# Expert gates of the dense part: one-hot rows as the stationary operand, 32 gate columns moving, no transposes and copies behind them

## The chip, the cores and the metric

One core of a Trainium2 chip runs the whole layer. The metric is the device time of one execution in microseconds (us), the median over several runs. Lower is better.

## The reference

One decoder layer on 256 tokens of width 2048, float32: two token mixers, then a PEER layer, which takes the last 1100 us or so. Only that layer is touched.

```python
def peer_ffn(h, w_peer_q, peer_keys, peer_u, peer_v):
    ...                                     # top 16 of 128 x 128 experts per token and head (8 heads)
    gate = jax.nn.softmax(top_s, axis=-1).astype(h.dtype)

    def block(args):
        hb, eb, gb = args
        u = peer_u[eb]                      # gathered rows
        act = jax.nn.gelu(jnp.einsum('bthkd,btd->bthk', u, hb), approximate=False)
        vv = peer_v[eb]
        return jnp.einsum('bthk,bthkd->btd', gb * act, vv)
```

## The kernel before, in words

An expert's number is a pair of keys (128 x 128). The kernel picks the 32 keys that are chosen most often. Experts on these keys ("dense") are not gathered: whole blocks of 128 rows are loaded, 1 MB each, 32 blocks of U and later 32 of V. All other picks are gathered by row: 16 units of 16 gathers for U and for V, 1 MB each, issued by GpSimd (POOL) with indirect DMAs, in one order, U and V in turn. U rows land in a ring of 5 places, V rows in a ring of 9.

- VectorE (DVE) multiplies each landed U tile with the activations, one "dot" of 2.3 us per gather, and then frees its place (`u_free`). After certain dots it does a piece of the gates' work: `after_dot(i)`, written out by number of dot.
- TensorE (PE) goes by periods: per period a group of four V tiles (line 2661: 32 matmuls in the profile, which free four V places), then `beside(period)`.
- ScalarE (ACT) makes GELUs, spreads numbers, and makes half of the one-hot rows.
- SyncE (SP) loads the dense blocks. Its first V block waits until all one-hot rows have been used (`hot_used`, since the one-hot rows lie where the V blocks will land).

The gates stage stands between the last dense U block and the first dense V block. It works on 16 chunks of 16 tokens, two chunks in each of the PE periods 28 to 35. For a token, `hot` is a 128 x 128 matrix (128 picks by 128 keys, one-hot in each row) and `hot_gate` is 128 x 32 (picks by the 32 dense keys, with the gate as value). Their product, contracted over the picks, is 32 x 128 gates of that token. Per chunk:

1. DVE `gates_of(c)`, lines 2006 and 2008, makes `hot_gate` in one of two buffers. It first waits until chunk c-2 has been used. It comes after dot 132 + 2c.
2. `hot` comes in pieces of 8 tokens, a ring of four: the even ones from ACT (`hot_of`, lines 1400 and 1404), the odd ones from DVE (`odd_hot_of`, line 2018), after dot 134 + 2c.
3. PE `dense_gates(c)`, line 2595: 16 matmuls, `hot_gate` stationary (32 columns), `hot` moving (128 columns). Four neighbours go to the four column groups of the array. Each matmul of float32 is two in the profile, so a chunk shows 32.
4. ACT `copy_gates(c)`, line 1412, copies the 128 x 512 result out of PSUM.
5. PE `turn_gates(c)`, line 2606 by the helper at line 2177, transposes it back to PSUM with 4 transposes, 8 records in the profile.
6. DVE `weigh_dense(c)`, line 2032, multiplies the dense activations with it, three instructions. Even chunks after dot 137 + 2c, odd ones after dot 136 + 2c.

At dot 149 DVE also merges the first half's sums (`merge_first`), and PE's group at the start of the ninth unit waits for the weighing of chunk 7.

Of the kernel before, what the change touches and what calls it, by code (L numbers as in the profile page):

```python
# [5 lines left out]
ALU = mybir.AluOpType  # L6
ACT = mybir.ActivationFunctionType
# [7 lines left out]
P = 128  # L15
BANK = 512
# [8 lines left out]
DENSE = 32  # L25
# [6 lines left out]
HOT = 8  # L32
HOT_RING = 4
CHUNK = 16
LANES = P // DENSE
NEG = -1.0e30
FAR = 3.0e38
TAKEN = -3.4e38
# [35 lines left out]
def hybrid_block(nc, x, g_norm1, w_in, g_cq, g_ckv, w_uq, w_ukv, g_qn, g_kn, w_iq, w_o_attn,  # L74
# [309 lines left out]
    with ExitStack() as ctx:  # L384
        def sem(name):
            return ctx.enter_context(nc.semaphore(name))
# [108 lines left out]
        hot_squared = sem("hot_squared")  # L495
        hot_made = sem("hot_made")
        hot_used = sem("hot_used")
        gates_copied = sem("gates_copied")
        gates_turned = sem("gates_turned")
        a_ready = sem("a_ready")  # L500
        dense_used = sem("dense_used")

# [137 lines left out]

        assert u_before(PICKS_AT + 1) == DENSE and v_halves(58) == v_halves(4 * UNITS)

        def gate_bank(c, turned=False):

            return ((small, pair_d) if c < CHUNKS // 2 else (A, B))[turned][:, c % 2, :]

        def spread(u):
            for n in range(4):
# [349 lines left out]
        def _(act):  # L998
# [405 lines left out]
                act.activation(hot[:, j % HOT_RING, :, :], hot[:, j % HOT_RING, :, :], ACT.Relu, scale=-1.0,  # L1404
                               bias=iota_k[:, 1:2]).then_inc(hot_ready, 1)

            def copy_gates(c):

                act.wait_ge(hot_used, HOTS * (c + 1))
                if c >= 2:  # L1410
                    act.wait_ge(gates_turned, c - 1)
                act.activation(u_t[:, c % 2, :], gate_bank(c), ACT.Copy).then_inc(gates_copied, 1)

            def hots(period):

                first = (period - CHUNKS_AT) * CHUNKS_EACH
                if 0 <= first < CHUNKS:
                    for c in range(first, first + CHUNKS_EACH):
                        hot_of(HOTS * c)
                    for c in range(first, first + CHUNKS_EACH):  # L1420
                        copy_gates(c)

            for g in range(4):
                lanes = slice(g * GROUP, (g + 1) * GROUP)
# [23 lines left out]
        def _(dve):  # L1448
# [574 lines left out]
            def weigh_dense(c):  # L2023

                if c == 0:
                    dve.wait_ge(d_taken, DENSE)
                dve.wait_ge(gates_turned, c + 1)
                tokens = slice(CHUNK * c, CHUNK * (c + 1))
                gates = gate_bank(c, True)[:, 0:CHUNK * DENSE].rearrange("p (t b) -> p b t", b=DENSE)
                for a, first in dense_parts:  # L2030
                    some = a[:, :, tokens]
                    dve.tensor_tensor(some, some, gates[:, first:first + a.shape[1], :], ALU.mult).then_inc(a_ready, 1)

            def after_dot(i):

# [107 lines left out]
        def _(pe):  # L2143
# [32 lines left out]
            def transpose_to(out, in_, n=P):  # L2176
                return pe.transpose(out, in_, ident[0:n, 0:n])  # L2177
# [401 lines left out]
            def dense_gates(c):  # L2579

                if c == 0:
                    pe.wait_ge(d_taken, DENSE)
                    pe.wait_ge(picks_back, 2)
                if c == CHUNKS // 2:
                    pe.wait_ge(merged, 2)
                if c >= 2:
                    pe.wait_ge(gates_copied, c - 1)
                pe.wait_ge(hot_gated, c + 1)
                o = gate_bank(c)
                for j in range(HOTS * c, HOTS * (c + 1)):  # L2590
                    pe.wait_ge(hot_made if j % 2 else hot_ready, j // 2 + 1)
                    for i in range(HOT):
                        n = (HOT * j + i) % CHUNK
                        g, to = n % LANES, n // LANES * NK
                        ins = pe.matmul(o[g * DENSE:(g + 1) * DENSE, to:to + NK], hot_gate[:, c % 2, n, :],
                                        hot[:, j % HOT_RING, i, :], start=True, stop=True)
                    ins.then_inc(hot_used, 1)

            def turn_gates(c):

                pe.wait_ge(gates_copied, c + 1)
                if c >= 2:
                    pe.wait_ge(a_ready, len(dense_parts) * (c - 1))
                o = gate_bank(c, True)
                for i in range(CHUNK // LANES):
                    ins = transpose_to(o[:, i * P:(i + 1) * P], u_t[:, c % 2, i * P:(i + 1) * P])
                ins.then_inc(gates_turned, 1)

            def dense_sums(i, t):

# [12 lines left out]
            def beside(period):  # L2623

                if period == 0:
                    favor_sums(3)
                    pe.wait_ge(h2_ready, NT)
                    for r in range(KC // 2):
                        turn_h2(r)
                    pe.wait_ge(h2_copied, KC // 2)  # L2630
                if period == PICKS_AT:
                    turn_picks()
                    pe.wait_ge(picks_back, 2)
                for b in dense_u(period):
                    dense_dots(b)
                for c in range(CHUNKS_EACH * (period - CHUNKS_AT), CHUNKS_EACH * (period - CHUNKS_AT + 1)):
                    if 0 <= c < CHUNKS:
                        dense_gates(c)
                for c in range(CHUNKS_EACH * (period - CHUNKS_AT), CHUNKS_EACH * (period - CHUNKS_AT + 1)):
                    if 0 <= c < CHUNKS:  # L2640
                        turn_gates(c)
                for n in v_halves(period):
                    dense_sums(n // NT, n % NT)

# [52 lines left out]
```

## Time and profile before

| what | value |
|---|---|
| median of 3 runs | 2489.79 us (2489.43 to 2491.03) |
| the profiled execution | 2496.67 us, its span 2495.0 us |
| busy share of the span | PE 87%, DVE 68%, ACT 41%, POOL 36% |
| granted TensorE clock, mean | 0.938 |
| HBM traffic | 844.56 MB |

Times in the rows are from the span's start. An engine's row lists its idle time before it in brackets and what ended it. PE are matmuls and PEld the loads of their stationary operand, which overlap with matmuls. Idle time of an engine that is not the bottleneck costs nothing; so what matters for a stage is which wait ends last.

### The profile page before, as it was taken

The page shows a single profiled execution, that of the slowest core. Times are in us where ns is not written, and L with a number is a line of the kernel's source. Part 1 is how long each engine was busy: PE and PEld are TensorE (multiplying, and loading weights), DVE is VectorE, ACT ScalarE, POOL GpSimd, SP SyncE. Part 2 cuts the span into 40 slices and gives each one's busy share as a digit, 9 for nine tenths or more (in the row PEclk, how much of TensorE's full clock was granted, in tenths as well). Part 3 has the DMA queues.
Part 4 walks back from the last instruction along what each step waited for, and adds up shares of the span by engine and source line. Part 5 has one row for each costly group of instructions (what it writes and reads, how often), then busy time and mean ns, then how long its engine had stood idle before and what let it go on. Part 6 is the DMA issues. An engine that isn't in the chain of part 4 may idle for free.

```text
span 2495.0 us, 37360 instructions
## 1 busy us (share of the span) xinstructions
PE 2177.5 (87%) x13055; PEld 1638.1 (66%) x13055; DVE 1699.0 (68%) x2694; ACT 1012.6 (41%) x2033; POOL 903.0 (36%) x633
## 2 busy tenths in 40 slices
PE   7999999999999999999995677887887567887876
PEld 6899889989989989987894345555554232332321
DVE  6888737767767767676677877676677974555442
ACT  5465545545545545444444224343336641111000
POOL 1400010010010010022015677565667886765653
PEclk9999999999999999999998789998988778998988
DMA  6444456665665665656678999899999899999997
GB/s 193 126 152 151 152 171 199 195 195 171 191 201 162 194 207 159 194 184 223 208 244 306 344 403 378 339 412 368 384 386 352 320 349 409 401 397 406 410 397 274
DMA packets 221252, 680.53 MB, mean 273 GB/s; under 512 B 40278, under 2 KB 75470, under 8 KB 165326
## 3 DMA queue, kind: packets, MB, share of 16 engines
q0 software_dynamic: 75584, 383.91, 39.5%
q1 hardware_dynamic: 145056, 294.92, 35.9%
q8 instruction: 64, 1.05, 0.2%
q14 instruction: 52, 0.43, 0.1%
q10 hardware_dynamic: 496, 0.23, 0.0%
HBM read 840.30 MB, written 4.26 MB: 338 GB/s over the span
## 4 chain that ended last, share of the span: by engine, by line
PE 56%; DMA 18%; DVE 9%; issue 7%; ACT 5%; POOL 4%; POOLq 0%; DVEq 0%; ACTq 0%; SPq 0%
DMA u_slots<-in_peer_u_dram,eid 9%; DMA v_slots<-in_peer_v_dram,v_eid 6%; PE pair_d L2561 4%; PE accB L2167 4%; PE accB L2168 4%; PE accB L2169 4%; PE accA L2159 3%; PE accA L2161 3%; PE accA L2160 3%; DVE u_slots L1939 3%; PE accA L2167 2%; PE accA L2169 2%; PE accA L2168 2%; PE accB L2159 2%; PE accB L2160 2%
## 5 line engine op out<-in xcount | busy, mean ns | idle before, releaser
L1456 DVE TENSOR_TENSOR w_lo<-w_raw,w_hi 128x1024 fp32r<-128x1024 f32 (+1 forms) x409 | 506.0, 1247 | 285.2 <-ACT w_hi L1006 283.1
L1939 DVE CUSTOM_DVE_ANT_0 u_slots<-u_slots,h 128x2048 f32<-128x2048 f32 x214 | 487.9, 2288 | 260.3 <-DMA u_slots<-in_peer_u_dram,eid 259.8
L1006 ACT ACTIVATE w_hi<-w_raw 128x1024 fp32r<-128x1024 f32 (+1 forms) x420 | 442.1, 1056 | 444.1 <-PE accB L2169 124.5
L926 POOL DMA_INDIRECT u_slots<-in_peer_u_dram,eid x214 | 315.1, 1473 | 303.6 <-DVE dots L1939 189.5
L953 POOL DMA_INDIRECT v_slots<-in_peer_v_dram,v_eid x208 | 325.4, 1565 | 124.2 <-issue 73.1
L2561 PE MATMUL pair_d<-h_t,u_t 128*128 128x256 f32 x1024 | 250.5, 394 | 30.0 <-ACT u_t L1372 30.0
L2561 PEld LDWEIGHTS pair_d<-h_t,u_t 128*128 128x128 f32 x1024 | 193.7, 197 | 61.4 <-ACT u_t L1372 37.6
L889 POOL TENSOR_TENSOR y_ch<-y_ch 128x512 f32<-128x512 f32 x8 | 11.0, 1378 | 550.9 <-ACT y_ch L1254 550.9
L1350 ACT ACTIVATE gelu_s<-dots 32x4 f32<-32x4 f32 x256 | 52.9, 207 | 386.9 <-DVE dots L1939 384.0
L1372 ACT ACTIVATE u_t<-small 128x512 f32<-128x512 f32 x128 | 72.9, 596 | 244.5 <-PE small L2177 244.1
L2661 PE MATMUL accA<-v_slots,weight 128*32 128x512 f32 x448 | 83.1, 786 | 93.1 <-DMA v_slots<-in_peer_v_dram,v_eid 45.6
L2159 PE MATMUL accB<-act_hi,w_hi 128*128 128x256 f32 x512 | 145.1, 283 | 1.9 <-ACT ya L1198 1.1
L2159 PE MATMUL accA<-act_hi,w_hi 128*128 128x256 f32 x512 | 146.3, 286 | 0.0
L2160 PE MATMUL accB<-act_lo,w_hi 128*128 128x256 f32 x512 | 144.8, 283 | 0.0
L2161 PE MATMUL accA<-act_hi,w_lo 128*128 128x256 f32 x512 | 144.8, 283 | 0.0
L2161 PE MATMUL accB<-act_hi,w_lo 128*128 128x256 f32 x512 | 144.8, 283 | 0.0
L2160 PE MATMUL accA<-act_lo,w_hi 128*128 128x256 f32 x512 | 144.8, 283 | 0.0
L2661 PE MATMUL small<-v_slots,weight 128*32 128x512 f32 x384 | 88.1, 799 | 65.0 <-DMA v_slots<-in_peer_v_dram,v_eid 55.6
L2167 PE MATMUL accB<-w_hi,act_hi 128*128 128x512 f32 (+1 forms) x352 | 138.0, 392 | 0.0
L2168 PE MATMUL accB<-w_lo,act_hi 128*128 128x512 f32 (+1 forms) x352 | 135.8, 386 | 0.0
L2169 PE MATMUL accB<-w_hi,act_lo 128*128 128x512 f32 (+1 forms) x352 | 135.7, 385 | 0.0
L2661 PEld LDWEIGHTS accA<-v_slots,weight 128*32 128x32 f32 x448 | 16.9, 130 | 130.4 <-issue 130.4
(505 smaller groups left out, 5338.9 us busy)
## 6 DMA issues: line engine op xcount, KB each, us to landing
w_raw<-in_w_in_dram SPq DMA_DIRECT2D x168, 512.0 KB, 3.6
w_raw<-in_w_in_dram SPq DMA_DIRECT2D x128, 256.0 KB, 3.1
w_raw<-in_w_o_ssm_dram SPq DMA_DIRECT2D x64, 512.0 KB, 4.6
dense_raw<-in_peer_u_dram SPq DMA_DIRECT2D x32, 1024.0 KB, 8.9
dense_raw<-in_peer_v_dram SPq DMA_DIRECT2D x32, 1024.0 KB, 8.8
w_raw<-in_w_o_attn_dram SPq DMA_DIRECT2D x32, 512.0 KB, 3.8
w_raw<-in_w_out_dram SPq DMA_DIRECT2D x32, 512.0 KB, 4.3
w_raw<-in_w_peer_q_dram SPq DMA_DIRECT2D x32, 512.0 KB, 4.7
```

Source lines behind the costliest of these rows:

```text
L926: pool.indirect_dma_start(u_slot(n), None, peer_u[0], bass.IndirectOffsetOnAxis(ap=eid[:, u, k:k + 1], axis=0), bounds_check=EXPERTS - 1, ...
L953: pool.indirect_dma_start(v_slot(n), None, peer_v[0], bass.IndirectOffsetOnAxis(ap=v_eid[:, u, m // 4, m % 4:m % 4 + 1], axis=0), bounds_c ...
L1006: act.activation(w_hi[:, slot, :, 0:w], w_raw[:, slot, :, 0:w], ACT.Copy).then_inc(hi_split, 1)
L1456: dve.tensor_tensor(w_lo[:, slot, :, 0:w], w_raw[:, slot, :, 0:w], w_hi[:, slot, :, 0:w].bitcast(F32), ALU.subtract).then_inc(lo_split, 1)
L1939: dve.tensor_tensor_reduce(slot, slot, h2[:, u // PH, :], DOT_SCALE, 0.0, ALU.mult, ALU.add, dots[:, u % 2, k:k + 1]).then_inc(u_free, 1)
L2159: pe.matmul(o, wh, ah, start=start and c % 2 == 0, stop=False, skip_group_check=True)
L2160: pe.matmul(o, wh, al, start=False, stop=False, skip_group_check=True)
L2161: ins = pe.matmul(o, wl, ah, start=False, stop=stop, skip_group_check=True)
L2167: pe.matmul(o, ah, wh, start=start, stop=False)
L2168: pe.matmul(o, ah, wl, start=False, stop=False)
L2169: ins = pe.matmul(o, al, wh, start=False, stop=stop)
L2561: ins = pe.matmul(pair_d[:, 0, b % 2 * T:(b % 2 + 1) * T], u_t[:, n % 2, i * P:(i + 1) * P], h2_t[:, kc, :], start=kc == 0, stop=kc == KC - 1)
```

## The change

The operands of the gates' matmul change places: `hot` (128 columns) is stationary and `hot_gate` (32 columns) moves. The result of a token is 128 keys by 32, which is how the weighing reads it, so steps 4 and 5 go. A piece of 8 tokens fills one PSUM bank (8 x 32 x 4 bytes of 2 KB); a chunk takes the same-named pair of banks (`small` for even chunks and `pair_d` for odd ones in the first half, `A` and `B` in the second). DVE's weighing now waits for the matmuls themselves, and PE waits for the weighing of chunk c-2 where it waited for its copy.

```diff
-        def gate_bank(c, turned=False):
-            return ((small, pair_d) if c < CHUNKS // 2 else (A, B))[turned][:, c % 2, :]
+        def gate_banks(c):
+            return ((small, pair_d) if c < CHUNKS // 2 else (A, B))[c % 2]
...
-            def copy_gates(c):
-                act.wait_ge(hot_used, HOTS * (c + 1))
-                if c >= 2:
-                    act.wait_ge(gates_turned, c - 1)
-                act.activation(u_t[:, c % 2, :], gate_bank(c), ACT.Copy).then_inc(gates_copied, 1)
...
                     for c in range(first, first + CHUNKS_EACH):
                         hot_of(HOTS * c)
-                    for c in range(first, first + CHUNKS_EACH):
-                        copy_gates(c)
...
-                dve.wait_ge(gates_turned, c + 1)
+                dve.wait_ge(hot_used, HOTS * (c + 1))
                 tokens = slice(CHUNK * c, CHUNK * (c + 1))
-                gates = gate_bank(c, True)[:, 0:CHUNK * DENSE].rearrange("p (t b) -> p b t", b=DENSE)
+                gates = gate_banks(c)[:, :, 0:HOT * DENSE].rearrange("p j (t b) -> p b j t", b=DENSE)
                 for a, first in dense_parts:
-                    some = a[:, :, tokens]
-                    dve.tensor_tensor(some, some, gates[:, first:first + a.shape[1], :], ALU.mult).then_inc(a_ready, 1)
+                    some = a[:, :, tokens].rearrange("p b (j t) -> p b j t", j=HOTS)
+                    dve.tensor_tensor(some, some, gates[:, first:first + a.shape[1], :, :], ALU.mult).then_inc(a_ready, 1)
...
                 if c >= 2:
-                    pe.wait_ge(gates_copied, c - 1)
+                    pe.wait_ge(a_ready, len(dense_parts) * (c - 1))
...
-                        g, to = n % LANES, n // LANES * NK
-                        ins = pe.matmul(o[g * DENSE:(g + 1) * DENSE, to:to + NK], hot_gate[:, c % 2, n, :],
-                                        hot[:, j % HOT_RING, i, :], start=True, stop=True)
+                        ins = pe.matmul(gate_banks(c)[:, j % HOTS, i * DENSE:(i + 1) * DENSE],
+                                        hot[:, j % HOT_RING, i, :], hot_gate[:, c % 2, n, :], start=True, stop=True)
                     ins.then_inc(hot_used, 1)
-
-            def turn_gates(c):
-                pe.wait_ge(gates_copied, c + 1)
-                if c >= 2:
-                    pe.wait_ge(a_ready, len(dense_parts) * (c - 1))
-                o = gate_bank(c, True)
-                for i in range(CHUNK // LANES):
-                    ins = transpose_to(o[:, i * P:(i + 1) * P], u_t[:, c % 2, i * P:(i + 1) * P])
-                ins.then_inc(gates_turned, 1)
```

How PE's instructions stand around the first two chunks (period 28) and the V group behind them, before:

```order
L2661 MATMUL accB<-v_slots,weight 32x512 x8
L2595 MATMUL small<-hot,hot_gate 32x128 x32
L2177 MATMUL pair_d<-ident,u_t 128x128 x8
L2661 MATMUL accA<-v_slots,weight 32x512 x3
L2661 MATMUL accA<-v_more,weight 32x512
```

and after (line 2661 is now 2636, line 2595 is 2583):

```order
L2636 MATMUL accB<-v_slots,weight 32x512 x8
L2583 MATMUL small<-hot_gate,hot 128x32 x16
L2583 MATMUL pair_d<-hot_gate,hot 128x32 x16
L2636 MATMUL accA<-v_slots,weight 32x512 x3
L2636 MATMUL accA<-v_more,weight 32x512
```

The shape is columns of the stationary operand by columns moved. The 32 matmuls of the two chunks stay where they were, with 128 columns to load and 32 to move in place of 32 and 128, and the 8 transposes behind them are gone.

ACT in the periods of chunks 4 and 5 and of chunks 6 and 7 (`hot` are the one-hot rows, `gm_s` and `gelu_s` belong to a unit's GELU), before:

```order
L1400 ACTIVATE hot<-iota_k,pick_t 128x128 x8
L1404 ACTIVATE hot<-hot,iota_k 128x1024
L1412 ACTIVATE u_t<-small 128x512 x2
L1341 ACTIVATE gm_s<-gate_m 32x4 x16
L1350 ACTIVATE gelu_s<-dots 32x4 x16
L1299 ACTIVATE v_eid<-eid 32x4 x8
```

and after:

```order
L1399 ACTIVATE hot<-iota_k,pick_t 128x128 x8
L1403 ACTIVATE hot<-hot,iota_k 128x1024
L1340 ACTIVATE gm_s<-gate_m 32x4 x16
L1349 ACTIVATE gelu_s<-dots 32x4 x16
L1298 ACTIVATE v_eid<-eid 32x4 x8
```

The two copies between the one-hot rows and the GELU, which wait for PE, are gone; the GELU's pieces follow the one-hot rows directly.

## Rows read from the trace of the kernel before

**Rows 1.** Busy time by stretch: us, engines with (instructions), PEclk, DMA share, GB/s:
```profile
core 0: us, PE busy (x) PEld busy (x) DVE busy (x) ACT busy (x) POOL busy (x), PEclk, DMA share, GB/s
1909.00:1912.00 3.00, 1.93 (x32) 1.51 (x32) 0.59 (x1) 2.97 (x10) 2.09 (x4) 0.55 1.02 421
1912.00:1916.00 4.00, 3.06 (x37) 2.15 (x38) 3.97 (x4) 2.09 (x4) 0.96 (x1) 0.50 1.01 420
1916.00:1920.00 4.00, 4.00 (x37) 1.33 (x35) 3.88 (x9) 3.90 (x15) 2.96 (x1) 0.98 0.80 332
1979.00:1983.00 4.00, 1.77 (x56) 1.29 (x52) 2.64 (x4) 0.60 (x1) 2.29 (x4) 1.00 0.97 369
1917.00:2031.00 114.00, 62.88 (x720) 30.94 (x712) 108.56 (x142) 73.11 (x222) 97.62 (x52) 0.72 0.89 319
2040.00:2420.00 380.00, 312.37 (x1144) 119.29 (x1144) 192.35 (x174) 33.07 (x160) 246.12 (x169) 0.92 1.00 405
```

**Rows 2.** SyncE's queue, waits from 1850 us on: total, times, longest:
```profile
SPq L779 <- PE accA L2595: 129.3, 1, 129.3
```

**Rows 3.** POOL in order of time: start, duration, instruction, [idle before <-releaser]:
```profile
1917.04 3.09 POOL L926 DMA_INDIRECT u_slots<-in_peer_u_dram,eid  x1 [4.08 <-DVE dots L1939]
1928.05 1.03 POOL L953 DMA_INDIRECT v_slots<-in_peer_v_dram,v_eid  x1 [0.30 <-issue]
...
1986.25 2.63 POOL L926 DMA_INDIRECT u_slots<-in_peer_u_dram,eid  x1 [0.30 <-issue]
```

**Rows 4.** DVE in order of time, in the gates stage:
```profile
1911.41 0.69 DVE L2006 TENSOR_TENSOR hot_gate<-pick_t,favor_f 128x512 f32<-128x512 f32 x1 [4.50 <-PE small L2595]
...
1960.05 0.69 DVE L2006 TENSOR_TENSOR hot_gate<-pick_t,favor_f 128x512 f32<-128x512 f32 x1 [1.62 <-PE small L2595]
...
1965.44 0.42 DVE L2032 TENSOR_TENSOR dense_head<-dense_head,pair_d 128x256 f32<-128x256 f32 x1 [0.64 <-PE pair_d L2177]
...
1980.33 0.69 DVE L2006 TENSOR_TENSOR hot_gate<-pick_t,favor_f 128x512 f32<-128x512 f32 x1 [1.99 <-PE accA L2595]
...
1982.80 2.28 DVE L1939 CUSTOM_DVE_ANT_0 u_slots<-u_slots,h 128x2048 f32<-128x2048 f32 x1
...
2027.09 1.22 DVE L2018 TENSOR_TENSOR hot<-pick_t,iota_n 128x1024 f32<-128x1024 f32 x1
...
2032.39 0.42 DVE L2032 TENSOR_TENSOR dense_head<-dense_head,accB 128x256 f32<-128x256 f32 x1 [1.87 <-PE accB L2177]
```

**Rows 5.** PE in order of time: the gates' matmuls:
```profile
1909.42 1.93 PE L2595 MATMUL small<-hot,hot_gate 128*32 128x128 f32 x32 [4.16 <-ACT hot L1404]
...
1979.20 1.50 PE L2595 MATMUL accA<-hot,hot_gate 128*32 128x128 f32 x48
...
2029.42 1.94 PE L2595 MATMUL accA<-hot,hot_gate 128*32 128x128 f32 x32 [1.59 <-ACT hot L1404]
```

**Rows 6.** Loads of a stationary operand of 128 columns (PEld), at full clock:
```profile
402.32 0.90 PEld L2177 LDWEIGHTS small<-ident,x_ch 128*128 128x128 f32 x8
...
430.88 0.65 PEld L2427 LDWEIGHTS small<-ones,y_ch 128*128 128x128 f32 x4
```

**Rows 7.** The matmuls of the second of them, and transposes at the lower clock:
```profile
431.11 0.51 PE L2427 MATMUL small<-ones,y_ch 128*128 128x1 f32 x4
...
1945.75 1.97 PE L2177 MATMUL pair_d<-ident,u_t 128*128 128x128 f32 x8
```

**Rows 8.** ACT, the copies in the second half as a group (busy, mean ns | idle before):
```profile
L1412 ACT ACTIVATE u_t<-accA 128x512 f32<-128x512 f32 x8 | 4.7, 592 | 27.3 <-PE accA L2595 27.3
```

**Rows 9.** ACT in order of time, before the second of the two GELUs:
```profile
2014.64 0.60 ACT L1412 ACTIVATE u_t<-accA 128x512 f32<-128x512 f32 x1 [7.21 <-PE accA L2595]
...
2022.12 2.45 ACT L1400 ACTIVATE hot<-iota_k,pick_t 128x128 f32<-128x128 f32 x8
```

More of the change, by code:

```diff
@@ L34 @@
 CHUNK = 16
-LANES = P // DENSE
 NEG = -1.0e30
@@ L497, in hybrid_block @@
         hot_used = sem("hot_used")
-        gates_copied = sem("gates_copied")
-        gates_turned = sem("gates_turned")
         a_ready = sem("a_ready")
@@ L641, in hybrid_block @@
         assert u_before(PICKS_AT + 1) == DENSE and v_halves(58) == v_halves(4 * UNITS)
-        def gate_bank(c, turned=False):
-            return ((small, pair_d) if c < CHUNKS // 2 else (A, B))[turned][:, c % 2, :]
+        def gate_banks(c):
+            return ((small, pair_d) if c < CHUNKS // 2 else (A, B))[c % 2]
+        assert HOT * DENSE <= BANK and CHUNK == 2 * HOT
         def spread(u):
@@ L2586, in dense_gates @@
                 if c >= 2:
-                    pe.wait_ge(gates_copied, c - 1)
+                    pe.wait_ge(a_ready, len(dense_parts) * (c - 1))
                 pe.wait_ge(hot_gated, c + 1)
-                o = gate_bank(c)
                 for j in range(HOTS * c, HOTS * (c + 1)):
@@ L2638, in beside @@
                         dense_gates(c)
-                for c in range(CHUNKS_EACH * (period - CHUNKS_AT), CHUNKS_EACH * (period - CHUNKS_AT + 1)):
-                    if 0 <= c < CHUNKS:
-                        turn_gates(c)
                 for n in v_halves(period):
```

## The prediction

> **What bounds the kernel now.** I read the busy time by stretch first, then the waits of each queue, then the engines one by one in order of time. From 2040 to 2420 us the DMA engines are at a share of 1.00 and 405 GB/s; in the gates stage, 1917 to 2031, they are at 0.89 and 319 GB/s [rows 1]. The stage's length matters in two ways. The first dense V block may be loaded only when the last one-hot row has been used: SyncE waits 129.3 us for that [rows 2]. And the gathers, which go on through the stage, set how much is left for the full stretch behind it. Everything after the stage is bytes over bandwidth, so a stage that ends x later with the gathers on time costs only 0.11x (the share that DMA was idle), and gathers that come x later cost 0.89x.
>
> What paces the gathers in the stage is POOL, which issues them. Before 1917.04 it stood 4.08 us until DVE had done the dot that frees a U place [rows 3]. From there to 2031 it is busy 97.62 us with 52 gathers, each after a fixed gap of 0.30, which makes 113.2 of 114 us [rows 1, 3]: it waits for practically nobody, so it never makes up what it loses at 1917. DVE is the second in line: 108.56 of 114 us busy, ahead of POOL by some us. PE is not a bound (62.88 us), ACT neither (73.11) [rows 1].
>
> DVE's idle time in the stage is five stalls, all for PE: 4.50 us at 1911.41 (`gates_of(2)` waits until chunk 0 is used), 1.62 at 1960.05 (the same for chunk 6), 0.64 at 1965.44 (a transpose), 1.99 at 1980.33 (chunk 8), 1.87 at 2032.39 (the transposes of chunk 14) [rows 4]. The first is the one that POOL's 4.08 us come from: the dot that POOL waits for stands behind that `gates_of(2)` on DVE.
>
> **What a chunk costs on PE, before and after.** Before: 32 records of 32 stationary columns, in four column groups side by side, 1.93 us at the lower clock at 1909.42, and 48 of them in 1.50 us at full clock at 1979.20, so about 1.1 for 32 [rows 5]. After: 32 loads of 128 columns, one after another. The trace shows such loads at full clock: 8 in 0.90 us, 0.112 each, with 128 columns moving [rows 6]. With one column moving, 4 matmuls take 0.51 us, 0.13 each, and their loads 0.16 each [rows 6, 7]. So the load sets the pace and fewer moved columns don't help: 32 columns moving cost what 128 and 1 cost, and I take 0.112, which makes 3.6 us a chunk. At the lower clock 8 transposes take 1.97 us, 0.246 each with the first one's latency [rows 7]; I take 0.22, or 7.0 us a chunk. So a chunk's gates go from 1.1 to 3.6 us at full clock and from 1.9 to 7.0 at the lower one. What goes is 8 records of transposes per chunk (0.9 or 2.0 us), which leaves PE with 1.6 us more per chunk at full clock, 3.1 at the lower one: 26 to 50 us over 16 chunks, in a stage in which it is idle for 51 us.
>
> The Trainium skill, "TensorEngine Tiling (Array Packing)", "When to Use Tiling", gives a rule against this change: where the moving side has 32 columns, swap the operands and use 4x column tiling, which is the kernel before. The rows agree with it. "TensorE: Matmul & The Clock Gate", "Back-to-back issue gap", lists 1 to 64 moved columns at about 60 cycles, 25 ns at full clock, when no load counts; by that alone a chunk would cost 0.8 us and the swap would be free. The one-column matmuls at 0.13 us speak against reading it so.
>
> **Part by part.**
> - First stall. PE begins chunk 0 at 1909.42, when ACT's one-hot rows are there; this doesn't change. Before, DVE went on at 1911.41, 2.0 us later. The clock stands at 0.55 and 0.50 until 1916 and at 0.98 from there [rows 1], after PE had idled 4.16 us [rows 5]. Ends: 3.6 us at full clock (DVE +1.6), 7.0 at the lower one (+5.0). Since PE now works without the pause it had, I take half of the loads at each level: 16 x 0.22 + 16 x 0.112 = 5.3 us, DVE +3.3. POOL stands at this very point, so its gathers come 3.3 us later too.
> - ACT's 16 copies at 0.59 us go, and with them its waits for PE (27.3 us for the second eight) [rows 8]. Off the path, but the GELU pieces and one-hot rows behind them move: the copy at 2014.64 waited 7.21 us and the next one-hot rows began at 2022.12 [rows 9]. They come some 7 us earlier, in the period of chunks 6 and 7 too.
> - Stall at 1960.05. ACT is earlier but PE is not: its V group and then 3.6 to 7.0 us for chunk 6. The stall of 1.62 becomes 0.3 to 3.7, in DVE's shifted time. I take no change.
> - Stall at 1965.44, 0.64 us, goes with the transposes.
> - Stall at 1980.33. PE comes from the V group that waits for the weighing of chunk 7, at full clock [rows 1]; chunk 8 takes 3.6 in place of 1.1: DVE +2.5 (+5 at the lower clock). POOL is 1.2 us behind DVE's dot here (dot 1982.80 to 1985.09, the gather for its place at 1986.25) [rows 3, 4], so of the DVE total since 1917 of -0.64 + 2.5 it takes 0.7.
> - PE's new wait for the weighing of chunk c-2, and behind it V groups: that weighing stands on DVE before the odd one-hot rows on which the pair of chunks ends anyway, so it delays nothing. V places: the group that begins in this stretch frees places by 1920.2, and the gather that takes the first one starts at 1928.05 [rows 3], 7.9 us of slack against 3 to 5 us that PE is late. Cost nothing; if the cover goes, POOL loses the difference.
> - The three weighing instructions per chunk read 2 x 8 tokens over two banks where they read 16 in one, same elements: 0, at most 0.05 us each, 2 us on DVE, which is ahead of POOL.
> - End of the stage. The last odd one-hot rows are made by 2028.3 [rows 4], then PE took until 2031.36 since ACT's came at 2029.3 [rows 5]. Now ACT's are early and PE needs 8 tokens, 1.8 to 3.5 us. With DVE 3.3 - 0.64 + 2.5 = 5.1 us late: 2033.4 + 2.6 = 2036.0, the first V block 4.6 us later. DVE's 1.87 at 2032.39 goes, behind everything.
>
> **The sum.** Gathers 3.3 + 0.7 = 4.0 us later, x 0.89 = 3.6; the V blocks 4.6 us later, x 0.11 = 0.5. Together +4.1 us. On the profiled execution that is 2496.7 to 2500.8; the median of the runs shown is 6.9 below it, so 2489.8 + 4.1 = 2493.9. Ends: 1.6 x 0.89 with the V blocks 1 us later gives +1.5; 5.0 + 3.5 for POOL and 9 for the V blocks give 7.6 + 1.0 = +8.6.
>
> **Rivals.**
> 1. The stage is stretched in full (slower by more than 0.2%). Mechanism: PE comes back to each pair of chunks after an idle stretch and so at the lower clock; chunk 0 takes 7.0, chunks 6 and 8 hold DVE by another 3.7 and 5, and POOL, with 1.2 us of slack at 1986, follows. It decides when the clock stays at 0.5 for most of a chunk. For it: the mean clock of 0.72 in the stage [rows 1]. Against: more matmul time should raise it. Price: 5.0 + 2.1 - 0.64 + 5 - 1.2 = 10.3 us of POOL at most, of which I take 8: 7.1 + 1 = +8, 2498.
> 2. The swap is nearly free and the stage gets shorter (faster). Mechanism: 32 moved columns go at the issue rate, 0.8 us a chunk; the place is 1909.42, chunk 0, DVE goes on 1.2 us earlier, and so does POOL, which passes it on; 1.62 and 0.64 at chunk 6 go as well, and the last chunk ends 2 us earlier. It decides as soon as a load costs under 0.06 us. Price: -1.2 x 0.89 - 4 x 0.11 = -1.5, 2488.3. Loads of 128 columns at 0.112 are in every row, so this is unlikely. A gain from elsewhere (ACT's earlier GELUs and the missing transposes let V groups free places sooner) ends at about the same time, since V places have slack already.
> 3. It is hidden: DMA's queue at 1912 to 1916 is full (1.01) [rows 1], a backlog that feeds the engines through a longer stall, and POOL then catches up while DVE stands. Price: the 0.5 of the V blocks, 2490.3. Against: the share is 0.80 at 1916 to 1920 already, and POOL has no idle time to catch up in.
>
> **Chances.** Forecast (first stall passes through) 0.5, rival 1 0.27, rival 2 0.06, rival 3 0.17. What a measurement tells from no change is about 0.2%, 5.0 us. The forecast at +4.1 lies under that bound, with a third of its own chance above it: slower 0.27 x 0.85 + 0.5 x 0.35 = 0.40; faster 0.05; same 0.55. The forecast's own range is 2491.3 to 2496.5; the range with the rivals is 2488.5 to 2499.0.
>
> **What would show it.** The row of chunk 0's matmuls at about 1909 lasts 3.6 to 7.0 us; loads of 128 columns come every 0.11 us at full clock. DVE's wait at `gates_of(2)` grows from 4.50 to about 7.8, POOL's wait there from 4.08 to about 7.4, and POOL has no other. The first V block is issued near 2036, and the DMA share before it falls below 0.89. Wrong would be: a pace of loads under 0.08 us; POOL waiting for V places; stalls of DVE over 3 us at many chunks; or an end that moves while gathers in the stage don't.

## The result, and the profile after

The changed kernel takes 2496.47 us (median of 12 runs, 2493.87 to 2501.35), the kernel before 2489.84 us (12 runs, 2488.40 to 2492.01). By the medians it is slower by 6.6 us. The ratio, taken over the rounds, is 1.0029 with a 95% interval of 1.0020 to 1.0038, which is 7.2 us [5.0, 9.5] and so just beyond what this measurement can tell from no change. The forecast was +4.1 us; the result lies at the upper edge of its own range (2496.5) and inside the range with the rivals. "No change" had the larger chance of the three, and that was not what came. In the later comparisons the kernel before scattered more (2485 to 2501), so their intervals are wider.

The profiled execution took 2501.13 us (span 2499.5; before: 2496.67 and 2495.0).

Busy time by stretch of the changed kernel, columns as in [rows 1]. The last three stretches of the stage are counted from its start, the first of the gates' matmuls (1907.63 here, 1909.42 before):
```profile
1904.00:1907.60 3.60, 0.00 (x0) 0.00 (x0) 0.65 (x2) 3.57 (x10) 2.99 (x3) 1.00 1.00 403
1907.60:1908.00 0.40, 0.37 (x4) 0.40 (x4) 0.00 (x0) 0.40 (x3) 0.40 (x1) 1.00 1.10 430
1908.00:1909.00 1.00, 1.00 (x7) 1.00 (x7) 0.00 (x0) 1.00 (x5) 0.69 (x2) 0.50 0.94 385
1909.00:1912.00 3.00, 3.00 (x16) 3.00 (x16) 0.00 (x0) 2.90 (x9) 1.38 (x2) 0.50 1.00 415
1912.00:1916.00 4.00, 4.00 (x20) 4.00 (x21) 1.61 (x3) 3.91 (x13) 0.00 (x0) 0.50 1.00 416
1916.00:1920.00 4.00, 4.00 (x21) 4.00 (x20) 4.00 (x7) 2.65 (x9) 0.01 (x1) 0.50 0.36 150
1917.00:2031.00 114.00, 101.99 (x650) 70.43 (x649) 105.96 (x142) 65.90 (x213) 86.83 (x52) 0.70 0.85 302
1908.00:2028.00 120.00, 107.99 (x667) 77.06 (x670) 105.67 (x141) 73.61 (x236) 86.29 (x53) 0.67 0.85 309
2028.00:2048.00 20.00, 16.40 (x108) 10.71 (x101) 16.20 (x21) 0.50 (x3) 17.79 (x8) 0.83 0.86 308
1908.00:2048.00 140.00, 124.39 (x771) 87.77 (x771) 121.87 (x161) 74.11 (x238) 104.07 (x61) 0.70 0.85 308
```

The same for the kernel before, of which only the stage itself was shown:
```profile
2029.00:2049.00 20.00, 14.76 (x85) 7.15 (x86) 11.45 (x15) 4.53 (x19) 16.65 (x12) 0.75 0.94 369
1909.00:2049.00 140.00, 82.05 (x845) 40.79 (x846) 123.96 (x162) 82.89 (x256) 115.32 (x67) 0.72 0.91 332
```

Three things are to be seen. DMA still runs full until 1916, on what had been issued before, and then falls to a share of 0.36 (0.80 in [rows 1]): this is the hole that the longer first stall makes. In the 140 us from the start of the stage the chip moves 308 GB/s where it moved 332. And PE's clock in 1916 to 1920 is 0.50, where it was 0.98 in [rows 1]. The first three rows say when it fell: it was still granted in full (1.00) while PE stood idle from 1904.0 to 1907.6 and for the first 0.4 us of chunk 0, and is 0.50 from 1908.0 on.

PE in order of time, the gates' matmuls of chunks 0, 1, 2 and 8 and the last ones (answering to [rows 5]):
```profile
1907.63 6.68 PE L2583 MATMUL small<-hot_gate,hot 128*128 128x32 f32 x32 [4.16 <-ACT hot L1403]
1914.13 7.01 PE L2583 MATMUL pair_d<-hot_gate,hot 128*128 128x32 f32 x32
1926.60 3.76 PE L2583 MATMUL small<-hot_gate,hot 128*128 128x32 f32 x32
...
1981.38 3.76 PE L2583 MATMUL accA<-hot_gate,hot 128*128 128x32 f32 x32
...
2032.23 5.15 PE L2583 MATMUL accB<-hot_gate,hot 128*128 128x32 f32 x32
```

Load pace: 3.76 / 32 = 0.117 us at full clock and 7.01 / 32 = 0.219 at the lower one, as forecast (0.112 and 0.22). But chunk 0 takes 6.68 us, not 5.3: from 1908.0 the clock stays at the lower level, 1.2 GHz, to the end of chunk 1, though PE is busy without a gap.

DVE in order of time: the two stalls that grew (answering to [rows 4]), a weighing, and two dots during which POOL issues its next gather:
```profile
1914.35 0.69 DVE L1996 TENSOR_TENSOR hot_gate<-pick_t,favor_f 128x512 f32<-128x512 f32 x1 [9.70 <-PE small L2583]
1919.04 0.41 DVE L2022 TENSOR_TENSOR dense_head<-dense_head,small 128x256 f32<-128x256 f32 x1
...
1919.77 2.28 DVE L1929 CUSTOM_DVE_ANT_0 u_slots<-u_slots,h 128x2048 f32<-128x2048 f32 x1
...
1962.78 0.68 DVE L1996 TENSOR_TENSOR hot_gate<-pick_t,favor_f 128x512 f32<-128x512 f32 x1
...
1985.18 0.69 DVE L1996 TENSOR_TENSOR hot_gate<-pick_t,favor_f 128x512 f32<-128x512 f32 x1 [4.83 <-PE accA L2583]
...
1990.59 2.28 DVE L1929 CUSTOM_DVE_ANT_0 u_slots<-u_slots,h 128x2048 f32<-128x2048 f32 x1
...
2032.70 1.22 DVE L2008 TENSOR_TENSOR hot<-pick_t,iota_n 128x1024 f32<-128x1024 f32 x1
```

DVE goes on 6.7 us after chunk 0's start (1914.35 - 1907.63), where it was 2.0 in [rows 4, 5]; its last one-hot rows begin 125.1 us after that start, where it was 117.7 (2027.09 - 1909.42).

POOL in order of time (answering to [rows 3]):
```profile
1908.40 0.99 POOL L925 DMA_INDIRECT u_late<-in_peer_u_dram,eid  x1 [0.31 <-issue]
1909.69 0.99 POOL L952 DMA_INDIRECT v_slots<-in_peer_v_dram,v_eid  x1 [0.30 <-issue]
1919.99 2.93 POOL L925 DMA_INDIRECT u_slots<-in_peer_u_dram,eid  x1 [9.30 <-DVE dots L1929]
...
1979.00 2.20 POOL L925 DMA_INDIRECT u_late<-in_peer_u_dram,eid  x1 [2.78 <-DVE dots L1929]
1982.35 0.99 POOL L952 DMA_INDIRECT v_more<-in_peer_v_dram,v_eid  x1 [1.15 <-PE pair_d L2636]
...
1990.81 2.92 POOL L925 DMA_INDIRECT u_slots<-in_peer_u_dram,eid  x1 [4.88 <-DVE dots L1929]
...
2033.94 3.04 POOL L925 DMA_INDIRECT u_slots<-in_peer_u_dram,eid  x1 [0.30 <-issue]
```

The last row is the 169th gather of U. In the kernel before the same gather starts here:
```profile
2031.68 0.99 POOL L926 DMA_INDIRECT u_slots<-in_peer_u_dram,eid  x1 [0.30 <-issue]
```

Counted from the start of the stage that is 126.3 us against 122.3: 4.0 us later. The gather at 1990.81 answers to the one at 1986.25 in [rows 3]: 83.2 us against 76.8, 6.4 us later.

SyncE's queue, the wait before the first V block (answering to [rows 2]):
```profile
SPq L778 <- PE accB L2583: 137.1, 1, 137.1
```

It is 7.8 us longer than in [rows 2]. The last gates' matmuls end 129.8 us after the stage began (2032.23 + 5.15 - 1907.63), before 121.9.

### The profile page after: what moved, and what is told of

It reads as the page before. It is cut to its first block, busy times and chain, and to the rows that moved or that the text cites. A ratio compares the mean times of both kernels' runs of the same rounds, so it can differ in the third digit from the quotient of the medians.

```text
span 2499.5 us, 37188 instructions
## 1 busy us (share of the span) xinstructions
PE 2228.0 (89%) x12991; PEld 1688.0 (68%) x12991; DVE 1699.6 (68%) x2694; ACT 1004.8 (40%) x2017; POOL 909.6 (36%) x633
## 4 chain that ended last, share of the span: by engine, by line
PE 56%; DMA 22%; DVE 8%; issue 6%; POOL 4%; ACT 3%; POOLq 0%; DVEq 0%; ACTq 0%; SPq 0%
DMA u_slots<-in_peer_u_dram,eid 13%; DMA v_slots<-in_peer_v_dram,v_eid 5%; PE accB L2157 4%; PE accB L2158 4%; PE accB L2159 4%; PE pair_d L2551 4%; PE accA L2149 3%; PE accA L2151 3%; PE accA L2150 3%; DVE u_slots L1929 2%; PE accB L2149 2%; PE accB L2151 2%; PE accB L2150 2%; PE accA L2157 2%; PE accA L2159 2%
## 5 line engine op out<-in xcount | busy, mean ns | idle before, releaser
L952 POOL DMA_INDIRECT v_slots<-in_peer_v_dram,v_eid x208 | 332.7, 1600 | 118.1 <-issue 72.4
L2636 PE MATMUL accA<-v_slots,weight 128*32 128x512 f32 x448 | 88.9, 828 | 99.1 <-DMA v_slots<-in_peer_v_dram,v_eid 57.1
```

Source lines behind the costliest of these rows:

```text
L952: pool.indirect_dma_start(v_slot(n), None, peer_v[0], bass.IndirectOffsetOnAxis(ap=v_eid[:, u, m // 4, m % 4:m % 4 + 1], axis=0), bounds_c ...
```

## The experiments

The theory: the time follows the bytes that are moved in the stage. They fall because chunk 0's loads hold DVE, and DVE holds POOL, and because the first V block comes later. Rival A: PE's added work costs as such, wherever it stands. Rival B: the loads cost this much only because the clock is low at chunk 0, after PE's idle stretch. Rival C: only the gathers count, and the V block's start is free.

**Chunk 0's gates four times, in the kernel before** (`b_delay0`), and the same edit with `c == 4` (`b_delay4`).
```
-                    for i in range(HOT):
+                    for i in [*range(HOT)] * (4 if c == 0 else 1):
```


> The kernel before, with the matmuls of chunk 0 done four times over (96 records more, same result). PE is then 4 to 5 us later with chunk 0 and with nothing else. Theory 1 (a stall at this place passes to the gathers nearly in full): VectorE's wait grows from 4.5 to about 9 us, GpSimd's with it, time +3.5 to +4.5 us, ratio 1.0015 to 1.0018. Rival C (the DMA queue hides it): +0 to +1 us, ratio 1.000.

> The same on the kernel before at chunk 4 in place of chunk 0: equal work added to TensorE (96 records) where VectorE arrives 4.4 us after the chunk is used. Theory 1: VectorE waits 0 to 1 us there and GpSimd has slack, +0 to +0.5 us, ratio 1.000. Rival A (added TensorE work costs wherever it lies): the same as the delay at chunk 0, +3.5 to +4.5 us, ratio 1.0015 to 1.0018.

Measured: 2493.49 us for chunk 0 (ratio 1.0008 [1.0000, 1.0017], +2.0 us) and 2490.75 for chunk 4 (0.9997 [0.9987, 1.0008]), against 2491.89. Of the kernel with chunk 0 four times, PE's row and POOL's first one behind its wait:
```profile
1908.49 5.80 PE L2595 MATMUL small<-hot,hot_gate 128*32 128x128 f32 x144 [4.16 <-ACT hot L1404]
...
1919.55 2.93 POOL L926 DMA_INDIRECT u_slots<-in_peer_u_dram,eid  x1 [7.94 <-DVE dots L1939]
```

POOL waits 7.94 us where it waited 4.08, and 321 GB/s are moved in the 140 us. (The row holds 144 records: the 128 of chunk 0 and the first half of chunk 1.) The same extra work four chunks later changes no stall and no time. Rival A promised 3.5 to 4.5 us there too, and the interval of `b_delay4` ends at 2.0: it falls, and it matters who stands behind PE at that place. The expected +3.5 to +4.5 us for chunk 0 didn't come in full: 3.9 us more of POOL's wait cost some 2.0 us [0, 4.2]. My price of 0.89 for each (3.4) lies inside that interval, so it is not refuted.

**The changed kernel with loads of 32 columns** (`a_load32`). Only the first 32 of the 128 keys are loaded and computed; the gates of the other 96 are left out.
```
-  ins = pe.matmul(gate_banks(c)[:, j % HOTS, ...], hot[:, j % HOT_RING, i, :], ...)
+  ins = pe.matmul(gate_banks(c)[0:DENSE, j % HOTS, ...], hot[:, j % HOT_RING, i, 0:DENSE], ...)
```


> The changed kernel in which each gates matmul loads only 32 of the 128 columns of the one-hot rows and writes 32 partitions; the rest of the gates is left out and stale. Waits, banks, weighing and the missing copies are those of the changed kernel. Theory 1 (the load of 128 columns makes chunk 0 take 6.7 us and holds VectorE): a chunk takes 32 x about 0.06 at the lower clock, 2 us or less, VectorE's waits return to 4.5 and 2 us or less, 2488 to 2490 us, ratio 0.999. Rival B (the weighing's two banks, the new wait, the moved GELUs): still 2495 to 2497, ratio 1.002 to 1.003.

Measured: 2486.34 against 2491.89 us, ratio 0.9978 [0.9969, 0.9988], 5.5 us faster than the kernel before, and more than the 0.999 that was expected. Its PE rows of chunk 0 and of one at full clock, and POOL's wait:
```profile
1904.92 1.88 PE L2583 MATMUL small<-hot_gate,hot 128*32 128x32 f32 x32 [4.16 <-ACT hot L1403]
...
1912.47 2.92 POOL L925 DMA_INDIRECT u_slots<-in_peer_u_dram,eid  x1 [4.08 <-DVE dots L1929]
...
1933.28 1.18 PE L2583 MATMUL small<-hot_gate,hot 128*32 128x32 f32 x32
```

By stretch, from its stage's start:
```profile
1905.00:2025.00 120.00, 61.06 (x748) 31.90 (x752) 115.62 (x153) 73.89 (x239) 99.47 (x56) 0.70 0.92 332
2025.00:2045.00 20.00, 14.60 (x52) 5.39 (x44) 10.09 (x12) 0.00 (x0) 16.65 (x12) 0.93 1.01 417
1905.00:2045.00 140.00, 75.66 (x792) 37.29 (x792) 125.71 (x164) 73.89 (x239) 116.11 (x67) 0.73 0.93 344
```

This splits the change in two. Without transposes and copies, and with loads as cheap as before, it gives 5.5 us. The loads of 128 columns cost about 12.7 us (1.0029 / 0.9978, from two comparisons, so give or take 3), which makes them the cause of the loss. My sum gave the removed parts next to nothing. A chunk takes 1.88 us here at the lower clock, with one column group and 32 columns moving, as it took 1.93 with four groups side by side and 128 moving [rows 5]. No run has a narrow load with 128 columns moving in one group, so what share the four groups had in the price before is not shown. The Trainium skill, "TensorEngine Tiling (Array Packing)", "When to Use Tiling", advises swapping operands and tiling by columns where the moving side is this narrow. The rows agree that leaving that form costs; they don't separate its narrow load from its column groups.

**More buffers for the gates** (`a_ring4`): `hot_gate` for four chunks in place of two, so `gates_of(2)` needn't wait for chunk 0.
```
-                hg = hot_gate[:, k % 2, :, :]
+                hg = gates_in(k)     # (hot_gate, hot_gate2)[k % 4 // 2][:, k % 2]
...
-                if k >= 2:
-                    dve.wait_ge(hot_used, HOTS * (k - 1))
+                if k == 2:
+                    dve.wait_ge(ut_used, U_TURNS * DENSE)
+                if k >= 4:
+                    dve.wait_ge(hot_used, HOTS * (k - 3))
```


> The changed kernel with four buffers of gates (hot_gate) in place of two, so that VectorE makes the gates of chunk c without waiting for chunk c-2; TensorE's matmuls are as in the changed kernel. Theory 1 (the time is lost because VectorE waits 9.7 us at chunk 0 and 4.8 us at chunk 8, and the gathers of GpSimd behind it): these waits at gates_of go, also the 4.5 us that the kernel before had, some of it returns one or two dots later at the ring of one-hot rows; gathers come 7 to 9 us earlier than in the changed kernel: 2488 to 2490 us, ratio to before 0.998 to 1.000. Rival A (TensorE's own longer work delays the V groups or the first V block, whatever VectorE does): no change against the changed kernel, 2496, ratio 1.003. Rival B (the weighing over two banks or the new wait costs it): ratio 1.003 as well.

Measured: 2492.25 against 2491.89; the ratio over the rounds is 1.0011 [1.0002, 1.0020], 2.7 us. That is less than the changed kernel's 1.0029, but not the 0.998 to 1.000 that was expected. DVE's rows show where the stall went:
```profile
1915.90 0.42 DVE L2030 TENSOR_TENSOR dense_head<-dense_head,small 128x256 f32<-128x256 f32 x1 [4.94 <-PE small L2591]
...
1922.65 0.42 DVE L2030 TENSOR_TENSOR dense_head<-dense_head,pair_d 128x256 f32<-128x256 f32 x1 [1.26 <-PE pair_d L2591]
```

The stall at `gates_of(2)` is gone and comes back in part at the weighing of the same chunk, one dot further on. That dot (1908.66, before the stall) frees a U place, so POOL has gathers to issue meanwhile: it waits 2.81 us for DVE in place of 9.30, though a second wait of 4.13 us follows at 1926.54, for which the profile names no releaser. Over the 140 us 326 GB/s are moved. Chunks 0 and 1 take 7.01 us each here, no less than in the changed kernel, and the gates still end sooner, 123.6 us after their start in place of 129.8. So a part of the loss hangs on DVE's waits at `gates_of` and not on PE's longer work as such; the intervals don't say how large a part.

**The changed kernel again** (`after_again`), **and with PE kept busy ahead of chunk 0** (`a_fill`).
```
+                if c == 0:
+                    for _ in range(5):
+                        pe.matmul(small[:, 0, :], ident[:, :], <512 columns of weight>, start=True, stop=True)
```


> The changed kernel once more, as the reference for its variants on the same chip: 6 to 7 us over before, ratio 1.0029.

> The changed kernel with five float32 matmuls of 512 columns, whose result nobody reads, in the 4.2 us in which TensorE idles ahead of chunk 0. Theory 1 with the clock (chunk 0 takes 6.7 us because TensorE comes out of an idle stretch at 1.2 GHz, and every microsecond of that is VectorE's): the granted clock stays at full level into chunk 0, it takes 3.6 us and VectorE waits 6 to 7 us in place of 9.7, data left at 140 us after the stage's start falls by about 1 MB: 2.5 to 3 us less than the changed kernel, ratio 1.0015 to 1.002. Rival (the loads themselves, with so few moved columns, keep the clock low whatever ran before): chunk 0 still takes 6 us or more, no change.

Measured, against 2490.51: again 2498.33 (1.0026 [1.0011, 1.0041]), filled 2497.23 (1.0021 [1.0010, 1.0032]); the two can't be told apart, where 2.5 to 3 us less were expected. Of the filled kernel, four stretches and PE's rows:
```profile
1900.00:1909.00 9.00, 9.00 (x54) 3.97 (x53) 5.29 (x5) 8.66 (x32) 7.51 (x5) 1.00 0.98 373
1910.00:1911.00 1.00, 1.00 (x12) 1.00 (x11) 0.00 (x0) 1.00 (x1) 0.69 (x2) 1.00 1.00 418
1911.00:1912.00 1.00, 1.00 (x7) 1.00 (x7) 0.00 (x0) 0.94 (x5) 0.32 (x1) 0.51 0.99 410
1912.00:1916.00 4.00, 4.00 (x20) 4.00 (x20) 3.94 (x4) 3.90 (x14) 0.00 (x0) 0.50 1.00 414
```
```profile
1907.94 4.06 PE L2587 MATMUL small<-hot_gate,hot 128*128 128x32 f32 x32
1911.81 7.01 PE L2587 MATMUL pair_d<-hot_gate,hot 128*128 128x32 f32 x32
```

With the gap filled, PE has full clock (1.00) until about 1911, 3 us into the loads, and takes 4.06 us for chunk 0; POOL waits 6.35 us in place of 9.30. Then the clock falls to 0.50 while PE is busy all the time, and chunk 1 takes 7.01. So both readings of the clock are right in part. The idle stretch ahead decides when it falls: in the changed kernel that was 0.4 us into chunk 0. But filling the gap doesn't prevent the fall, which comes during the loads themselves. Rival B is right in that the clock sets chunk 0's length. It is not the whole cause: with full clock at chunk 0 the kernel is still slower than before (1.0021 [1.0010, 1.0032]). What the filled gap gains, if anything, is lost in the intervals.

**The first V block held until the 169th U place is free, in the kernel before** (`b_latev`).
```
             sp.wait_ge(hot_used, CHUNKS * HOTS)
+            sp.wait_ge(u_free, 169)
```


> The kernel before, in which the first dense V block is requested only after dot 168, some 13 us later than the last gates allow; the gathers are not touched. It prices a late first V block by itself. The recorded sum took 0.11 of each us: +1.5 us, ratio 1.0006. By bandwidth (about 319 GB/s with gathers alone against 405 with V blocks beside them) it is 0.21 to 0.25 of each us: +2.8 to +3.3 us, ratio 1.0012; at 140 us after the stage's start 1.1 MB more are left than in before. If V groups behind it on TensorE hold up the gathers too, more.

Measured: ratio 1.0016 [1.0003, 1.0028], 4.0 us. The gathers start where they started (the 169th of U 122.3 us after the stage began), and the first V block comes 10.0 us later than before, not 13 as expected (139.3 against the 129.3 of [rows 2]). SyncE's wait, and by stretch:
```profile
SPq L796 <- DVE dots L1940: 139.3, 1, 139.3
...
1908.00:2028.00 120.00, 66.93 (x760) 33.56 (x760) 112.84 (x148) 78.33 (x238) 98.89 (x55) 0.71 0.91 325
2028.00:2048.00 20.00, 6.95 (x72) 3.66 (x72) 11.83 (x16) 4.26 (x18) 16.95 (x11) 0.67 0.88 318
```

Nothing differs in the first 120 us (325 GB/s in both kernels); in the next 20 it is 318 where the kernel before moves 369. 51 GB/s over 20 us are 1.0 MB, at 405 GB/s 2.5 us, or 0.25 for each us that the V block is late. That lies inside the interval, as does the forecast's price (0.11 x 10.0 = 1.1): against 0.11 speak the bytes, not the time. Rival C falls: the V block's start is not free.

**Chunk 0 alone with 32-column loads** (`a_l32_c0`), **and chunks 8 to 15 alone** (`a_l32_8on`), both in the changed kernel. In these chunks the gates of 96 of the 128 keys are left out.
```
+                        cols = DENSE if c == 0 else P        # the other: c >= 8
+                        ins = pe.matmul(gate_banks(c)[0:cols, ...], hot[:, j % HOT_RING, i, 0:cols], ...)
```


> The changed kernel in which the matmuls of chunk 0 alone load 32 of the 128 columns (96 keys of these 16 tokens are left out). It prices the 128-column loads at the place of the largest stall. Theory 1: VectorE's wait there falls from 9.5 to 4.5 us, the data left at 140 us after the stage's start from 174.7 MB by 1.2 to 1.5, and the time by 3 to 3.7 us against the changed kernel: ratio to before 1.0013. Rival (the cost lies in the second half of the stage and at its end): under 1 us, ratio 1.0025.

> The changed kernel in which the matmuls of chunks 8 to 15 load 32 of the 128 columns (96 keys of the second 128 tokens are left out). Theory 1: the wait at chunk 8 falls from 4.8 to 2 us and the gates end some 5 us earlier against the stage's start (129.7 to about 124), of which the gathers give 2 us and the V blocks 1: data left at 140 us 1.2 to 1.5 MB less, 3 to 4 us under the changed kernel, ratio 1.0013. Rival (all comes from chunk 0, the rest is covered by the slack of GpSimd): under 1 us, ratio 1.0025.

Measured, against 2490.03: 1.0014 [1.0004, 1.0025] and 1.0023 [1.0012, 1.0033]. With chunk 0 cheap, POOL's first wait is the 4.08 us of before, yet DVE still stands 4.79 us at chunk 8, and the gates end 126.5 us after their start. POOL also has a wait that it had in neither kernel, 2.77 us for V places that PE frees late (`accB`), just behind chunk 1's full-length loads. The ratio is what the theory gave, about half of the loss. With chunks 8 to 15 cheap, DVE's wait at chunk 8 falls to 2.12 us, POOL's 4.88 us there is gone, and the gates end after 123.7 us, all as the theory has it; but the ratio isn't (1.0013 was expected), and lies nearer to its rival's 1.0025. The intervals of the two kernels overlap, so the split between the early and the late chunks is not settled by them.

**Without DVE's gate stalls, in the kernel before** (`b_ring4w`): four buffers as above, and the weighing of chunks 0 and 1 two dots later.
```
+                if n in (2, 3):
+                    weigh_dense(n - 2)
-                if n >= 0 and n % 4 < 2 and ...
+                if n >= 4 and n % 4 < 2 and ...
```


> The kernel before with four buffers of gates in place of two and the weighing of chunks 0 and 1 two dots later. Nothing else changes. Theory 1 (what VectorE waits at chunk 0 passes to the gathers, and the stage's end to the V blocks): VectorE's 4.5, 1.6 and 2.0 us at gates_of go, some 1 to 3 us come back at the weighing, the gates end 3 to 5 us earlier, 0.8 to 1.2 MB less are left at 140 us: 2 to 3 us faster than before, ratio 0.9988 to 0.9992. Rival (GpSimd paces the gathers and loses nothing at chunk 0): within 1 us of before, ratio 1.000.

Measured: 2491.80 against 2490.51, 1.0001 [0.9990, 1.0012], where 2 to 3 us less were expected; the rival (POOL paces the gathers) is nearer. The gates end 3.4 us sooner, the gathers hardly (the 169th 1.0 us). DVE reaches its dots earlier and waits there for the rows' transfers. So a stall at this place seems to cost when it grows (+2.0 us in `b_delay0`) and to give nothing when it goes (+0.2 us); each of the two is known to some 2 us only.

**ACT's order in the kernel before** (`b_act`), **and with the buffers** (`b_act_ring`): the gates' GELUs of units 8 and 9 ahead of the copies, the one-hot rows ahead of the pieces of the next GELU.
```
-                if u:
+                if u and u not in (8, 9):
                     spread_gates(u)
...
+                    if period % 4 == 2:
+                        spread_gates(period // 4 + 1)
...
+                    hots(4 * u + q)
                     if u and top_units(u):
                         spread_part(top_units(u), q)
-                    hots(4 * u + q)
```


> The kernel before with ScalarE's work reordered: the gates of the next unit (gm_s) are spread before the copies that wait for TensorE, and the expert numbers after the one-hot rows in place of before them. Same work. It tests what the changed kernel gained by having no copies in this queue: chunk 0 can start 3.5 us earlier, VectorE's 4.5 and 1.6 us waits shrink to about 1 and 0, the last one-hot rows of ScalarE come at 2026 in place of 2029. Theory 1: gates end 3 to 4 us earlier, 0.4 to 0.8 MB less are left at 140 us, 1 to 2 us faster than before, ratio 0.9993. Rival (GpSimd paces the stage, as the four-buffer variant of before showed): ratio 1.000.

> Both variants of the kernel before together: ScalarE's order and four buffers of gates with the first two weighings two dots later. Theory 1: VectorE has no wait over 1 us in the stage, gates end 4 to 6 us earlier than before, 2 to 3 us faster, ratio 0.999. Rival: GpSimd's gathers set the pace, VectorE then waits for landed rows instead, ratio 1.000.

Measured: 2487.22 against 2490.03, 0.9991 [0.9978, 1.0003], and 2488.73, 0.9993 [0.9981, 1.0004]. Probably a little faster than the kernel before, but neither interval excludes no change, and no gain from adding the buffers can be seen. No version that does the whole computation beats the kernel before beyond doubt.

**All runs by one measure.** GB/s are those of the 140 us from the stage's start, as in the rows above. The estimate is (332 - GB/s) x 140 us / 405 GB/s, with 332 for the kernel before; "measured" is ratio - 1 times 2490 us. Each GB/s comes from one profiled execution, each ratio from 11 or 12 runs.

| kernel | GB/s | estimate, us | measured, us |
|---|---|---|---|
| after | 308 | +8.3 | +7.2 |
| after_again | 311 | +7.3 | +6.5 |
| a_l32_c0 | 319 | +4.5 | +3.5 |
| b_delay0 | 321 | +3.8 | +2.0 |
| a_fill | 322 | +3.5 | +5.2 |
| a_l32_8on | 322 | +3.5 | +5.7 |
| b_latev | 324 | +2.8 | +4.0 |
| a_ring4 | 326 | +2.1 | +2.7 |
| b_delay4 | 330 | +0.7 | -0.7 |
| b_ring4w | 335 | -1.0 | +0.2 |
| b_act | 343 | -3.8 | -2.2 |
| a_load32 | 344 | -4.1 | -5.5 |
| b_act_ring | 345 | -4.5 | -1.7 |

Each estimate lies within 3 us of its measurement, about the width of the intervals, though the window of each starts at another time (1904 to 1909). That fits the reading that PE, DVE and ACT count in this stage through the bytes that they let go. It is an agreement over 13 runs, not a test by itself: no run holds the bytes and changes the rest.

## Why the prediction was right, and where its size was off

The path was the forecast's: longer loads, DVE's stall, POOL's gathers, the first V block. Its two terms were both too small, and one gain that it put at nothing was not nothing.

- **What bounds the kernel** held: bytes over bandwidth behind the stage, POOL's gathers in it. The chain from chunk 0 through `gates_of(2)` and the dot to POOL is read from the rows after, and borne out by the stalls of `b_delay0` against `b_delay4` and by `a_ring4`.
- **Load pace** held: 0.117 and 0.219 us for 128 columns, with 32 moving.
- **First stall** was under-sized. The forecast took half of chunk 0's loads at full clock, 5.3 us and +3.3 for DVE and POOL. It took 6.68; DVE's wait grew to 9.70 us, where "What would show it" had 7.8, and POOL's to 9.30, where it had 7.4. Both came 4.7 us later, counted from chunk 0's start (6.7 against 2.0, and 1919.99 - 1907.63 = 12.4 against 1917.04 - 1909.42 = 7.6). The argument was that more work on PE raises the clock. The clock fell 0.4 us into chunk 0 and stayed low through 13 us of loads without a gap, and `a_fill` shows it falling during these very loads. Here the first rival was right, and the result, +6.6, lies nearer to its +8 than to the forecast's +4.1.
- **Stalls at chunks 6 and 8.** Chunk 6 has none any more (1962.78 follows without a wait), where I left 1.62; the turn's 0.64 is gone as forecast; chunk 8 has 4.83, +2.84 against +2.5. Here the first rival was wrong: chunk 8 was not at the lower clock. Not foreseen were three small waits of DVE, 0.73, 0.96 and 0.87 us, at the like places of other chunks.
- **POOL "never makes up what it loses at 1917"** was wrong in both halves. It did wait again (2.78 and 4.88 us for DVE; the 1.15 for PE was 1.09 before), and it did make up. It was 4.7 us late at the first gather, 6.4 at 1990.81 and 4.0 at the 169th of U. The last is the very number of the forecast, but by two errors. How it makes up stands in the rows. An issue of POOL that begins during a dot ends 0.87 us after the dot: 1919.99 + 2.93 = 1922.92 against 1919.77 + 2.28 = 1922.05, and 0.86 us at 1990.81. So it goes for every such issue of the 140 us, 32 before and 29 after (0.85 to 0.88 us each). An issue that begins beside no dot lasts 0.99 to 1.04 us, in all but 7 of 65. So POOL is held by DVE twice, by the dot that frees a place and by the dot that it meets, and while DVE stands its gathers are short. From 1917 to 2031 the mean is 1.67 us (86.83 / 52) against 1.88 (97.62 / 52 [rows 1]).
- **Gathers' term** was under-sized: forecast 3.6 us. From the start to 120 us later, 309 GB/s in place of 325 (`b_latev` up to there runs like the kernel before) are 1.9 MB, 4.7 us, and a part of the next 20 us belongs to it as well.
- **V blocks' term** was furthest off by ratio. The forecast said 4.6 us later x 0.11 = 0.5. They came 7.8 us later (137.1 against 129.3): DVE's last one-hot rows were 7.4 us late, where I had 5.1, and PE ended 3.5 us behind them (2037.38 - 2033.92) where I had 2.6. PE has no idle time before its last two chunks, so there it is its own work that ends last: the last chunk takes 5.15 us, between its 3.76 at full and 7.01 at the lower clock. And 0.11 was the wrong price. DMA's share of 0.89 goes with 319 GB/s, the share of 1.00 with 405 [rows 1]: by bytes 0.21 of the bandwidth was idle, not 0.11, and `b_latev` lost 0.25 us of bytes for each us. By that, 7.8 us are 2.0 us (an estimate). From 120 to 140 us after the start 308 GB/s in place of 369 are 1.2 MB, 3.0 us; the other 1.0 is then the later gathers'.
- **ACT's copies and the transposes** were given nothing. `a_load32` says that with cheap loads all the rest of the change together is worth 5.5 us, which hid a part of the loads' price. That the removed parts give it, and that the changed kernel has it in full, is the likely reading, not a separate test. That the GELUs' place on ACT is a part of it is suggested by `b_act`, not shown.
- **Two banks for the weighing** cost nothing: 0.41 us for 128x256 as in [rows 4]. (A piece of 8 tokens, 8 x 32 x 4 bytes, takes 1 KB of its bank of 2 KB; "The change" says that it fills it.)

In sum, by bytes: 4.7 + 3.0 = 7.7 us, against 6.6 by the medians and 7.2 by the ratio. The forecast's +4.1 was near because errors cancelled in part: the stall and the price of the V blocks were too small, and POOL made up what it was not expected to. Open stays how much the early and the late chunks each hold of the loss, and why the clock falls in unbroken loads.

## What to carry to other kernels

Where a stationary operand is used for one short matmul, its load can be the price. Here 128 stationary columns took 0.12 us at full clock whether 32 or 128 columns moved; 32 took about 0.04, with 32 moving in one column group or 128 in four side by side. Before giving up a narrow stationary side to save transposes, multiply this out at the lower clock too, and at the place where another engine stands behind it. Price idle DMA by GB/s against the full stretch's GB/s, not by its busy share.

## What the runs showed of the hardware

- The granted clock fell from 1.00 to 0.50 while PE was busy without a gap, in loads of 128 columns with 32 moving each (`a_fill`, 1909 to 1916), and stayed at 0.50 from 1908.0 to the end of chunk 1 at 1921.1 in the changed kernel. With PE idle just before (1904.0 to 1907.6) it was still 1.00.
- 32 matmuls with 32 stationary columns take 1.88 us at the lower clock in one column group with 32 columns moving (`a_load32`), and 1.93 in four side by side with 128 moving [rows 5].
- POOL's issue of a gather lasts 0.99 us when DVE stands. When it begins during a dot of 2.28 us, it ends 0.85 to 0.88 us after the dot's end, up to 3.09 us in all (61 issues in the two kernels).
- With the first V block 10.0 us late and nothing else changed (`b_latev`), the next 20 us moved 318 GB/s in place of 369.
